# Gate, C and X projections moved into the attention rounds, V regathered per head pair, and output banks finished without accumulators

## The edit

- B, C and X leave the blocks of the projection. The normalised own tokens stay in SBUF (`hown`), and 60 products (C, X, B for four channel groups and five blocks of up to 412 columns) use two PSUM banks of their own between attention rounds, one or two in each round, behind the sums.
- Attention goes by rounds of two batches, 13 for a pair of heads: four for the scores of dilation 1, whose weights are kept for all 2048 queries; one for two halo tokens; then for each residue r modulo 4 one with dilation 4 and one with dilation 16. The sums of the first of these also take dilation 1, and the output banks are complete after the second. The sums of round R stand behind the scores of round R + 1.
- Queries are kept by residue modulo 16. Denominators of dilations 1 and 16 are summed with up to 512 columns in one product.
- The output banks are divided in place: ScalarE makes the reciprocal from PSUM, VectorE multiplies into the output. There are no accumulators, and GpSimd has no arithmetic in projection and attention; VectorE normalises all 8 chunks of a block. There is one pair of output banks instead of two.
- All V tiles go through DRAM by head pair, in pieces of 128 columns, and are loaded for one head pair at a time, two pairs held.
- The weights of B, C and X, the tables and the output weights are loaded at other points.

```diff
-        gs = [(what, oc) for oc in range(4) for what in "BCX"]
         if i == 0:
-            return ([("sq", "m")] + vs + [("st", "m"), ("ln", "m"), ("h", "m")] + ks + [("sq", j + 1)] + qs
-                    + [("st", j + 1), ("ln", j + 1), ("h", j + 1)] + gs)
+            return ([("sq", "m")] + vs + [("st", "m"), ("ln", "m"), ("h", "m")] + [("sq", j + 1)] + ks
+                    + [("st", j + 1), ("ln", j + 1), ("h", j + 1)] + qs)
         if j == NB - 1:
-            return vs + ks + qs + gs
+            return vs + ks + qs
         m = [("M", 2 * (i - 1) + k) for k in range(2)]
-        return [("sq", j + 1)] + vs + [("st", j + 1), ("ln", j + 1)] + m[0:1] + ks + [("h", j + 1)] + qs + m[1:2] + gs
+        return [("sq", j + 1)] + vs + [("st", j + 1), ("ln", j + 1)] + m[0:1] + ks + [("h", j + 1)] + qs + m[1:2]
...
+    S_BANK, F_BANK, O_BANK = [0, 1, 2, 3], [4, 5], [6, 7]
...
     for hp in range(4):
-        n_grp = 0
-        for c in range(4):
-
-            m = 512 + 128 * c
-            u = [[unit(4, r, m, 0, 128, m, r, 4), unit(4, r, m - 128, 128, 128, m, r, 4)] for r in range(4)]
-            m = 2048 + 512 * c
-            u += [[unit(1, 0, m + 128 * i, 0, 256, m + 128 * i, 128 * i, 1)] for i in range(3)]
-            u.append([unit(1, 0, m + 384, 0, 128, m + 384, 384, 1), unit(1, 0, m - 128, 128, 128, m, 0, 1)])
-            for k in range(4):
-                batches.append(dict(hp=hp, kind="c", no=c, di=1 - k // 2, units=u[2 * k:2 * k + 2], first=k == 0, last=k == 3))
-        for g_ in range(4):
-            u = [[unit(16, r, 128, 0, 128, 128, 128 * (r // 4), 1), unit(16, r, 0, 128, 128, 128, 128 * (r // 4), 1)]
-                 for r in range(g_, 16, 4)]
-            for k in range(2):
-                batches.append(dict(hp=hp, kind="d", no=g_, di=2, units=u[2 * k:2 * k + 2], first=k == 0, last=k == 1))
-        u = [unit(1, 0, 1920, 0, 2, 2046, 0, 1), unit(1, 0, 1792, 2, 2, 2046, 0, 1)]
+        u1 = [[unit(1, 0, 2048 + 128 * i, "full", 8 * i)] for i in range(15)]
+        u1.append([unit(1, 0, 3968, "own", 120), unit(1, 0, 1920, "prev", 0)])
+        for k in range(4):
+            new_round(None, [dict(hp=hp, kind="1", no=2 * k + b_, units=u1[4 * k + 2 * b_:4 * k + 2 * b_ + 2]) for b_ in range(2)])
+        ux = [unit(1, 0, 1920, (0, 2)), unit(1, 0, 1792, (2, 2))]
         for k, r in enumerate((2, 3)):
-            u += [unit(4, r, 384, 4 + k, 1, 511, k, 1), unit(4, r, 256, 6 + k, 1, 511, k, 1)]
-        u += [unit(16, 14 + k, 0, 8 + k, 1, 127, k, 1) for k in range(2)]
-        batches.append(dict(hp=hp, kind="x", no=0, di=0, units=[u], first=True, last=True))
-    n_grp = 0
-    for b_ in batches:
-        b_["grp"] = n_grp
-        n_grp += b_["last"]
-    N_BT, N_GR = len(batches), n_grp
-    hp_end = [max(i for i, b_ in enumerate(batches) if b_["hp"] == hp) + 1 for hp in range(4)]
-    hp_grp = [batches[hp_end[hp] - 1]["grp"] + 1 for hp in range(4)]
-
-    def by_token(acc, k):
-
-        x = acc[:, :, 2:NE].rearrange("p a (r n) -> p a n r", r=4)[:, :, 128 * k:128 * k + 128, :]
-        return x[:, 0, :, :], x[:, 1, :, :]
+            ux += [unit(4, r, 384, (4 + k, 1), k), unit(4, r, 256, (6 + k, 1), k)]
+        ux += [unit(16, 14 + k, 0, (8 + k, 1), k) for k in range(2)]
+        new_round((hp, "x", True), [dict(hp=hp, kind="x", no=0, units=[ux])])
+        for r in range(4):
+            u4 = [[[unit(4, r, 512, "full", 0)], [unit(4, r, 640, "full", 32)]],
+                  [[unit(4, r, 768, "full", 64)], [unit(4, r, 896, "own", 96), unit(4, r, 384, "prev", 0)]]]
+            new_round((hp, r, False), [dict(hp=hp, kind="4", no=r, units=u) for u in u4])
+            u16 = [[[unit(16, 4 * k + r, 128, "own", k), unit(16, 4 * k + r, 0, "prev", k)] for k in (2 * b_, 2 * b_ + 1)]
+                   for b_ in range(2)]
+            new_round((hp, r, True), [dict(hp=hp, kind="16", no=r, units=u) for u in u16])
+    N_BT, N_RD = len(batches), len(rounds)
...
+    conv_units = [(oc, j) for oc in range(4) for j in range(NCB)]
+    bcx_items = [(what, oc, j) for oc, j in conv_units for what in "CXB"]
+    bcx_no = {it: g_ + 1 for g_, it in enumerate(bcx_items)}
+    N_BCX, N_CV = len(bcx_items), len(conv_units)
+    FILL_END = N_RD - 5
+    twice = [R for R in range(FILL_END) if group_of[R] is not None and group_of[R][1] != "x" and not group_of[R][2]]
+    twice = twice[0:N_BCX - 2 - FILL_END]
+    fill_of, left_ = {}, bcx_items[2:]
+    for R in range(FILL_END):
+        take_ = 1 + (R in twice)
+        fill_of[R], left_ = left_[0:take_], left_[take_:]
+    assert not left_
+
+
+    prod_at, taps_at = {}, {}
+    for oc, j in conv_units:
+        at = {what: -1 for what in "CXB"}
+        for R in fill_of:
+            for what, oc_, j_ in fill_of[R]:
+                if (oc_, j_) == (oc, j):
+                    at[what] = R
+        taps_at.setdefault(at["X"] + 1, []).append((oc, j))
+        prod_at.setdefault(max(at["X"] + 2, at["B"] + 1), []).append((oc, j))
...
+        def bcx(what, oc, j):
+            g_ = bcx_no[what, oc, j]
+            b = take(F_BANK[(g_ - 1) % 2])
+            t0, n = CB[j]
+            pe.wait_ge(d_wb[oc % 2], 16 * (oc // 2 + 1))
+            w3 = wb3[oc % 2][:, 8 * "BCX".index(what):8 * "BCX".index(what) + 8, :]
+            run(bank(b, n), [(w3[:, kc, :], hown3[:, kc, t0 - H0:t0 - H0 + n]) for kc in range(8)]).then_inc(s_bg, 1)
+            m = cv_no[oc, j]
+            free[b] = {"B": (s_cv1, m), "C": (s_c1, m), "X": (s_u1, m)}[what]
...
+            if not last:
+                p4 = p1.rearrange("p (h u c) -> p h u c", h=2, u=16)
+                head = lambda x: (lambda h: x[64 * h:64 * h + 64])
+                for i in list(range(0, 15, 2)) + list(range(1, 15, 2)):
+                    pair(head(num3[:, :, 8 * i:8 * i + 16]), values(unit(1, 0, 2048 + 128 * i, "full")),
+                         lambda h: v3(p4[:, h, i, 64 * r:64 * r + 64], 4))
+                    if i == 0:
+                        pair(head(den3.rearrange("p k (u x) -> p u k x", x=16)), own_of,
+                             lambda h: p4[:, h, 0:16:2, 64 * r:64 * r + 64].rearrange("p u (k x) -> p u k x", k=4))
+                        opened = True
+                pair(head(den3[:, :, 8:120].rearrange("p k (u x) -> p u k x", x=16)), own_of,
+                     lambda h: p4[:, h, 1:15:2, 64 * r:64 * r + 64].rearrange("p u (k x) -> p u k x", k=4))
+                for out3, lhs in ((num3, values(unit(1, 0, 3968, "own"))), (den3, own_of)):
+                    pair(head(out3[:, :, 120:128]), lhs, lambda h: v3(p4[:, h, 15, 64 * r:64 * r + 64], 4)[:, :, 0:8])
+                for out3, lhs in ((num3, values(unit(1, 0, 1920, "prev"))), (den3, ctx_of)):
+                    pair(head(out3[:, :, 0:8]), lhs, lambda h: v3(p4[:, h, 15, 64 * r:64 * r + 64], 4)[:, :, 8:16])
+
+            for b_, n in enumerate(rounds[R]):
...
+                if last:
+                    for part, lhs in ((0, own_of), (1, ctx_of)):
+                        m = pair(lambda h: den[64 * h:64 * h + 64, 256 * b_:256 * b_ + 256].rearrange("p (u c) -> p u c", u=2), lhs,
+                                 lambda h: p_[:, 512 * h:512 * h + 512].rearrange("p (u c) -> p u c", u=2)[:, :, 128 * part:128 * part + 128],
+                                 b_ == 1 and part == 1)
...
+        for R in range(N_RD):
+            if R + 1 < N_RD:
+                qk(R + 1)
+            if group_of[R] is not None:
+                av(R)
+                if group_of[R][1] == "x":
+                    for b in O_BANK:
+                        free[b] = (s_at, grp_no[R])
+            for it in fill_of.get(R, []):
+                bcx(*it)
+            if R == N_RD - 3:
+                ostat(0, 0)
+            if R == N_RD - 2:
+                pe.wait_ge(s_mx, 1)
+                pe.wait_ge(d_wout, 16)
+                for oc in range(2):
+                    half_of(0, 0, oc, take(bank_no["op", 0, oc]))
...
+        def recip_of(R):
+
+            gr, w = grp_no[R], 2 if group_of[R][1] == "x" else 512
+            x = rec[gr % 2][:, 0:w]
+            act.wait_ge(s_av, av_no[R])
+            if gr > 2:
+                act.wait_ge(s_at, gr - 2)
+            a.activation(out=x, in_=bank(O_BANK[1], w), func=AF.Ln, bias=vcol(C_TINY)).then_inc(s_aln, 1)
+            act.wait_ge(s_aln, gr)
+            a.activation(out=x, in_=x, func=AF.Exp, scale=-1.0).then_inc(s_ard, 1)
...
+        for R in range(N_RD):
+            if R - 1 in grp_no:
+                recip_of(R - 1)
+            if R == N_RD - 3:
+                ors(0, 0)
+            if R + 1 < N_RD:
+                exps(R + 1)
+            for what, oc, j in fill_of.get(R, []):
+                if what == "C":
+                    c_copy(oc, j)
+            if R % 13 == 5 and R // 13 < 3:
+                table(R // 13 + 1)
+            if R == N_RD - 4:
...
+        def conv_u(oc, j):
+            m, n = cv_no[oc, j], CB[j][1]
+            if j > 0:
+                np_ = CB[j - 1][1]
```

(218 more changed lines are left out.)

466 lines of the change are left out of this document (196 added, 270 removed).

## The computation

```python
def hybrid_mixer(h, rel_bias, w_in, w_short_conv, g_attn_out, g_conv_out, w_out):
    proj = h @ w_in
    q, k, v, gate_b, gate_c, x_in = jnp.split(proj, [...], axis=-1)   # six groups of 512 columns
    # 8 heads x 64; (window, dilation) = (128, 1), (512, 4), (2048, 16); q scaled by 64 ** -0.5
    branches = [dilated_window_attention(qh, kh, vh, rel_bias, w, d) for (w, d) in DILATED_PATTERNS]
    # a query sees keys t - j * dilation, j = 0..128, with a bias; the three are merged by
    # their softmax denominators: sum of numerators / sum of denominators
    conv = gate_b * causal_dwconv(gate_c * x_in, w_short_conv)         # three taps
    mixed = jnp.concatenate([rms_norm(attn, g_attn_out), rms_norm(conv, g_conv_out)], axis=-1)
    return mixed @ w_out
```

## Where the time went without the edit

| | |
|---|---|
| time, median of 3 | 1125.4 us |
| span of the profiled execution (slowest core) | 1123.8 us |
| granted TensorE clock of that core, mean | 0.976 |
| TensorE busy | 1053.4 us (94%) |
| VectorE busy | 679.9 us (61%) |
| ScalarE busy | 569.1 us (51%) |
| GpSimd busy | 230.9 us (21%) |
| TensorE busy between 0 and 50 us | 25.44 us |
| TensorE busy between 100 and 280 us | 177.75 us of 180 |

### Its profile

How to read it: one execution, slowest core, us unless ns; L and a number is a source line. 1 busy time by engine, 2 the same in 40 slices (tenths; PEclk the granted TensorE clock), 3 DMA queues, 4 the chain that set the end, 5 groups by cost and what they waited for, 6 DMA issues and landing times.

```text
span 1123.8 us, 21451 instructions; the slowest of 8 cores (1114.7 to 1123.8 us)
## 1 busy us (share of the span) xinstructions
PE 1053.4 (94%) x7744; PEld 621.9 (55%) x7744; DVE 679.9 (61%) x1139; ACT 569.1 (51%) x848; POOL 230.9 (21%) x220
## 2 busy tenths in 40 slices
PE   2897999999888977999999999999999999999996
PEld 1454566668656654655555555555555555555553
DVE  0563633543798877764466689888888888113334
ACT  2443434333788877545465376666666666012111
POOL 1432222110032132000000024444444444100000
PEclk9998999999999879999999999999999999999998
DMA  8894532215600047913000003222222223902223
GB/s 186 195 219 170 151 90 73 51 29 141 179 3 3 3 77 171 229 50 57 1 1 2 1 1 57 38 38 39 38 38 38 39 38 51 156 1 60 61 61 119
DMA packets 28262, 83.10 MB, mean 74 GB/s; under 512 B 2176, under 2 KB 16640, under 8 KB 25344
## 3 DMA queue, kind: packets, MB, share of 16 engines
q0 software_dynamic: 9744, 35.68, 19.6%
q1 hardware_dynamic: 18416, 46.06, 13.0%
HBM read 104.82 MB, written 12.58 MB: 104 GB/s over the span
## 4 chain that ended last, share of the span: by engine, by line
PE 83%; DVE 5%; DMA 4%; ACT 4%; issue 3%; POOL 0%; SPq 0%; DVEq 0%; ACTq 0%; POOLq 0%
PE psall L453 60%; PE psall L757 14%; PE psall L602 5%; PE psall L574 3%; DVE e_sb L1162 2%; ACT e_sb L898 2%; PE psall L535 2%; DMA w_in<-w_in 1%; DMA xs<-xb 1%; DMA V<-vscr 1%; DVE hN L1069 1%; DVE acc L1146 1%; PE psall L746 1%; ACT acc L852 0%; DVE kT L1069 0%
## 5 line engine op out<-in xcount | busy, mean ns | idle before, releaser
L453 PE MATMUL psall<-hf,wup 128*128 128x412 bf16 (+1 forms) x1760 | 308.3, 336 | 0.1
L453 PEld LDWEIGHTS psall<-hf,wup 128*128 128x128 bf16 x1760 | 170.4, 97 | 137.7 <-issue 0.5
L1412 POOL TENSOR_TENSOR act<-tg,tv 128x410 bf16<-128x410 f32 (+1 forms) x110 | 116.2, 1057 | 313.0 <-ACT tg L1021 313.0
L453 PE MATMUL psall<-hN,w_in 128*128 128x384 bf16 (+3 forms) x1152 | 170.3, 309 | 0.9 <-DMA w_in<-w_in 0.9
L757 PE MATMUL psall<-act,wdn 128*128 128x410 bf16 (+1 forms) x880 | 158.9, 336 | 0.0
L453 PEld LDWEIGHTS psall<-hN,w_in 128*128 128x128 bf16 x1152 | 112.7, 98 | 56.3 <-issue 1.6
L757 PEld LDWEIGHTS psall<-act,wdn 128*128 128x128 bf16 x880 | 85.7, 97 | 67.9 <-issue 0.5
L1033 ACT ACTIVATE tv<-psall,vecs 128x410 f32<-128x410 f32 (+1 forms) x110 | 76.3, 694 | 64.2 <-PE psall L453 64.2
L898 ACT ACTIVATE e_sb<-psall 128x1024 bf16<-128x1024 f32 x96 | 94.7, 1022 | 17.9 <-PE psall L535 16.6
L1290 DVE SCALAR_TENSOR_TENSOR tv<-psall,vecs,tv 128x410 f32<-128x410 f32 (+1 forms) x110 | 70.7, 643 | 47.3 <-ACT tv L1033 47.3
L1069 DVE SCALAR_TENSOR_TENSOR hN<-xs,vecs,rstd 128x384 bf16<-128x384 f32 (+2 forms) x72 | 51.3, 778 | 74.2 <-ACT rstd L776 74.2
(11 more groups left out here) (126 smaller groups left out, 1312.4 us busy)
## 6 DMA issues: line engine op xcount, KB each, us to landing
wup<-w_up POOLq DMA_DIRECT2D x22, 512.0 KB, 5.2
xs<-xb SPq DMA_DIRECT2D x7, 1536.0 KB, 11.7
yT<-xres SPq DMA_DIRECT2D x16, 410.0 KB, 4.4
w_in<-w_in POOLq DMA_DIRECT2D x6, 1024.0 KB, 13.4
wdn<-w_down POOLq DMA_DIRECT2D x8, 704.0 KB, 14.7
xres<-xT SPq DMA_DIRECT2D x3, 1640.0 KB, 18.9
xs<-xb SPq DMA_DIRECT2D x4, 1024.0 KB, 5.3
V<-vscr SPq DMA_DIRECT2D x2, 2048.0 KB, 12.6
```

What stands on the lines that cost most here:

```text
L453: m = t.matmul(out, lhsT=lhsT, rhs=rhs, start=i == 0, stop=i == len(pairs) - 1)
L1412: g.tensor_tensor(out=act_of(j, q)[:, 0:n], in0=tg[i % 3][:, 0:n], in1=tv[i % 3][:, 0:n], op=ALU.mult).then_inc(s_ab, 1)
```

## On the chip

Slower: a run takes 5.8% more time than it did.

The changed kernel took 1188.3 us (median) where the kernel before took 1124.9: ratio 1.0575, 95% interval 1.056 to 1.059. It is slower by about 63 us. In some executions one die runs at a lower clock (here one of four for each kernel, 1148 and 1282 us), and the ratios leave these out. The profiled execution spans 1186.2 us at a mean TensorE clock of 0.957.

A forecast was written before the change was run, and what follows sets the result against it. ScalarE and VectorE were to set the pace in the scores. The joined stage, 162 us of TensorE work plus waits, came to 204 against 226, saving 22; with 5 and 4 for weight loads, 31 in all: 1094 us, range 1068 to 1122.

The forecast's parts named there:

- what moves out of the projection: Projection: the 96 passes of B, C and X over 2060 columns, worth about 85 us, move between the attention scores.
- where attention began: Attention before the change: 141 us in the chain of waits, from the last projection product to the last sums.
- the 22 us that the stage was to save: Attention joined with B, C and X: 204 us, where before 85 and 141 made 226, so 22 saved.
- fewer early weight loads: Start of the kernel: fewer weights loaded early save about 5 us.
- earlier output weights: Behind attention: output weights that are loaded earlier save 4 us.
- the waits in the joined stage: Attention joined with B, C and X: waits of some 32 and some 10 us on top of 162 of TensorE work.
- Division: VectorE in attention: 16 shorter finishes of the output banks add about 11 us.
- The one pair of output banks: Attention rounds: the single pair adds about 0.3 us of wait in rounds outside the weighing waits.
- Weighings: Sums wait about 1.5 us in two of three of 32 rounds, as a gate step precedes the weighings: some 32 us.
- Clock: TensorE in the joined stage: lower clock (0.97 or further down) named only in the way to the other side.
- TensorE's own work: Joined stage: 78 us for attention plus 84 for B, C and X, 162 in all, before waits.
- The stated way to the other side: Waits ahead of sums reach 2.5 us every round and lower the clock: stage 240 us, kernel about 1130; slower by over 2%: 0.10.

## Review

### Why the prediction was wrong

The prediction was 1094 us, with a range of 1068 to 1122; measured were 1188.3 us against 1124.9 before.

**The main cause.** In each round TensorE does the sums directly behind the next scores, and the B, C and X products after them. With nothing but these products put between scores and sums, the kernel took 1113.4 us instead of 1188.3. That order loses 75 us, more than the whole 63 us by which the change was slower. A second cause adds to it: VectorE writes the result of the division of the output banks to columns 16 apart, and with a contiguous write alone the kernel took 1151.6 us, 37 less. With both put right it took 1094.7 us, 94 less, so the two overlap by 18 us. The traces divide the 75: in the joined stage TensorE was idle for 283.1 - 204.6 = 78.5 us with the products last and for 29.2 us with the products between, 49 us less; and it was busy 204.6 against 178.8 us with the same 2606 products, 26 us less, at a granted clock of 0.86 against 0.97.

**How the order costs it.** Two ways, about equal.
- VectorE has a gate step of the convolution at the head of its round, and ScalarE a copy of a C product ahead of the reciprocal of the denominators. Both need a product that TensorE makes only after the sums, and weighings (the exponentials times the table of biases), reciprocal and division stand behind them in program order. In six of the 16 groups of 512 columns the reciprocal began 2.0 us after its sums, and in seven others the division began 1.2 to 1.8 us after its reciprocal; with the products between scores and sums it was 0.2 and 0.1 us in these. With only the gate steps and copies moved behind the division, and TensorE's order left, the kernel took 1150.2 us: 38 us gained. The page "PSUM — Partial Sum Buffer" of the Trainium skill, section "Engine vs sequencer instructions", calls the queues of ScalarE and VectorE "strict FIFO". By that rule a copy that waits holds up the reciprocal behind it, and the trace agrees: one reciprocal began 2.1 us after its sums, behind a 0.5 us copy that waited for its product, and one 0.2 us after them with the products between.
- TensorE has only the scores and one product to do between the last sums of a group and the next, which wait for the one pair of output banks: 16 waits, 50.4 us in all, up to 4.1 us each. With the products between it most often had two products there, and 18.0 us were left. The share of this way, 37 us, is what the 75 leave; no run has it alone.

**Right: what moves out of the projection.** It was priced at 85 us from 0.165 us for a product of 384 columns. The projection ended at 206.2 us instead of 291.5: 85.3 us.

**Misread: where attention began.** The prediction took 141 us for attention before, counted from a piece of the chain of waits at 284 us. The window shows TensorE at projection products without a gap until 291.5 us, and attention took 133.8 us. So the 22 us that the stage was to save were 7 too many even at 204 us for the stage after. The prediction also counted 5 us for fewer early weight loads: TensorE was busy 25.4 of the first 50 us before and 26.4 after, and the projection got shorter by no more than the 85 us of B, C and X, so nothing came of it. The 4 us for earlier output weights came out in size (698.5 against 694.7 us behind the last sums), but by luck: in the kernel before TensorE waited for no DMA there. Its longest wait was 3.4 us for VectorE's normalisation of the convolution's output, and in the kernel after the first products of the output projection are made before the last sums.

**The step that failed: the waits in the joined stage, and what they do to the clock.** The stage was put at 204 us, 162 of TensorE's work and 42 of waits, and took 285. In its window TensorE was busy for 204.6 us and idle for 78.5. The waits were named, in the right places, and their price was wrong; a lower clock was in the sum at nothing.
- Division: "about 11 us" for 16, as if 512 elements cost 0.7 us each. They took 2.3 us each, 36.9 in all, because neighbours of the result are written 16 columns apart. With a contiguous write (the tokens then in another order, so only its time is of use) a division took 0.69 us, and the kernel 1151.6 us instead of 1188.3. That is 26 us more on VectorE than was counted, 16 times inside the loop that TensorE waited for.
- The one pair of output banks: "about 0.3 us" in some rounds. It was 3.2 us in each of 16, 50.4 in all. Left out of the sum were the slow write (32.0 us left without it) and that the reciprocal has to wait for the copy, or the division for gate step and weighings (35.1 left with gate steps and copies behind the division). With all products ahead of attention, a second pair made the kernel 40 us faster (1202.0 to 1162.3 us).
- Weighings: about 32 us of waits of the sums were expected because of gate steps ahead of the weighings. Under the name of the weighings the trace has 19.8 us. But with gate steps and copies behind the division, the waits for weighings and division together fell from 70.2 to 38.7 us, so this term was about right in size, and half of it stands under the division.
- Clock: the sum was made at full clock. After a 4 us wait the sums of a group took 3.7 us at a granted clock of 0.50 (1.2 GHz), where they took 2.0 us at 1.00 (2.4 GHz) after one of 1.3 us. The whole stage ran at 0.86; with the products between it ran at 0.97, and TensorE was busy 26 us less.

**TensorE's own work** was put at 162 us in the joined stage. In the kernel that loses least to waits (products between scores and sums, and a division with a contiguous write) it was busy for 175 us at a clock of 0.98, so this term was 13 us short even without the clock.

**The stated way to the other side** was this one (waits ahead of the sums in every round, and a lower clock), at 240 us for the stage and 1130 us for the kernel. It had the mechanism, and its waits were right: 2.5 us in each of 32 rounds are 80 us, and TensorE was idle for 78.5. It named a lower clock, but gave it no time: TensorE was busy 204.6 us where this way kept 162. So the stage took 45 us more than its 240.

**Where the gain is.** With the products between scores and sums and the division's write contiguous, the joined stage takes 191 us against 219 (85.3 + 133.8) and the kernel 1094.7 us, 2.5% below the kernel before. That is a measure and not yet a kernel to use, as its tokens are in another order. With the products between alone, which leaves the tokens in their order, it was 0.8% below (1113.4 us, ratio 0.9916, 0.9899 to 0.9933). That 1094.7 is close to the predicted number is luck, for its terms are others. How much the small value tiles, loaded by head pair, or the narrower sums cost by themselves was not tried.

### What to carry to other kernels

When independent work is interleaved with a chain that crosses three engines, put it where the chain waits, between the producer's step and the consumer's, and ask of every other engine what stands at the head of its queue in that round: a cheap step that needs a late product delays all behind it. For each buffer with a single copy, write down the whole loop from its last write to its next (here sums, reciprocal, division, sums, 6.2 us), with what stands ahead of each step on its engine and durations from the same access pattern, and compare it with the work that can run in between. A wait that is repeated on TensorE should be priced twice, once as idle time and once as slower work behind it; here it was 49 and 26 us.

### What the runs showed of the hardware

- A VectorE product of two float32 operands (one in PSUM) of 512 elements took 0.69 us with a contiguous bfloat16 result and 2.3 us with a result written 16 elements (32 bytes) apart, nothing else changed. The page "SBUF — State Buffer" of the Trainium skill, in the section "Door 1: The DMA port swizzle", says that SBUF has lines of 16 bytes and that bfloat16 can be strided by up to 8 for free; a stride of 16 is beyond that, and the trace agrees in direction, with a factor of 3.3 measured.
- A weighing on VectorE (two operands in SBUF) took 0.69 us with GpSimd idle. In the kernel before, the mean of 0.83 us is a mixture: 84 of 96 took 0.68 to 0.69 us, and the 12 that a GpSimd product overlapped took 1.36 to 2.26 us. Four GpSimd products, and one weighing beside them:

```profile
326.69 9.14 POOL L1379 TENSOR_TENSOR kT<-acc 128x512 bf16<-128x512 f32 x4
...
327.40 1.81 DVE L1162 TENSOR_TENSOR e_sb<-e_sb,tab 128x1024 bf16<-128x1024 bf16 x1 [1.62 <-ACT e_sb L898]
```

- Pairs of products for the two heads, which write to different halves of the partitions, ran side by side: 0.055 us from one pair of 128 columns to the next, where a product of 384 columns without a partner took 0.165 us, three times as much.
